# Two expert layers on one core: queries of tokens 128-255 first, indices picked earlier, two table pieces loaded ahead, and sixteen dense tokens scored by gathered rows instead of eight

## What was changed

Four things change. (1) The queries are made in jobs of 128 tokens instead of 256, those of tokens 128 to 255 for all four pieces of the query weights first, then the other tokens; of the four pieces the first is read a second time, since the ring holds three. (2) The indices of tokens 128 to 255 are picked after the second score job instead of the sixth. (3) The first two pieces of table u are loaded during the query stage into buffers of their own, which lie over gather buffers 4 to 7 and the buffers of the spread tokens and the one-hots; the gathers into those buffers and the spreads wait for the score jobs that read them. (4) Sixteen dense tokens instead of eight (144 to 159) are scored by gathered rows: the dense score matmuls have 144 columns instead of 152, and there are 112 groups of gathered u rows per layer instead of 104. With this the order of the dot products on VectorE shifts (`DOTS_BEFORE`: the first 38 groups, of which 12 go to GpSimd, are dotted ahead of the first one-hots, instead of the first 18), and so do the places of the other small jobs.

```diff
@@ -63,13 +63,11 @@
 TD = T - ROW_TOKENS
 GTOK = P // PH
 RGROUPS = ROW_TOKENS // GTOK
-MIXED = GTOK // 2
-MTOPK = TOPK // 2
-MSLOTS = NSEL // MTOPK
+MIXED = GTOK
 TS = TD - MIXED
 SGROUPS = RGROUPS + 1
 ROWS = RGROUPS * TOPK
-SROWS = MTOPK + ROWS
+SROWS = SGROUPS * TOPK
@@ -82,21 +80,13 @@
...
-POOL_ROWS, SUM_LAG = 12, 9
-DOTS_BEFORE, DOTS_NUM, DOTS_DEN = 18, 9, 4
+POOL_ROWS, SUM_LAG = 12, 6
+DOTS_BEFORE, DOTS_NUM, DOTS_DEN = 38, 37, 20
 SPREAD_MIXED, SET_MIXED = 24, 25
-EXP_AFTER, SELECT_AFTER = 20, 22
+EXP_AFTER, SELECT_AFTER = 16, 18
+AHEAD = 2
+QUERY_ORDER = [(1, 0), (1, 1), (1, 2), (1, 3), (0, 1), (0, 2), (0, 3), (0, 0)]
@@ -337,10 +326,12 @@
...
+        ahead_at = a_at[0] - (RING - 4) * D
         XNG = take(2, D)
         oh_at = a_at[0]
         OH = take(4, BATCH, P)
         SELT = take(3, T)
+        UA = [view(ahead_at + n * WSIZE, WSIZE) for n in range(AHEAD)]
@@ -397,9 +388,9 @@
...
-        IDX_AFTER = 5
-        SPREAD_AFTER = [0, 1, 20, 28, 35, 42, 49]
-        IX_SPLIT = [(0, 1), (1, 4), (4, SGROUPS)]
+        IDX_AFTER = 1
+        SPREAD_AFTER = [4, 5, 19, 23, 33, 42, 50]
+        IX_SPLIT = [(0, 4), (4, SGROUPS)]
@@ -991,8 +982,8 @@
...
-                def sub_scores(t, b):
-                    jobs.wait_read(pe, f"pq{2 * t + 1}")
+                def sub_scores(b, t):
+                    jobs.wait_read(pe, f"pq{b}{t}")
                     name = f"sc{b}{t}"
                     ps = begin(name)
                     for j in range(4):
@@ -1000,30 +991,53 @@
                                   KEYS[:, (4 * t + j) * NK:(4 * t + j + 1) * NK], True, True)
                     end(last, name)
 
-                for t in range(4):
-                    if t == 1:
-                        inverse_columns(2)
+                first_query.append(len(loads))
+                query_tiles = {}
+
+                def query_tile(t):
+
                     tile, w = layer_weights("peer_wq_2", t * WSIZE, WSIZE)
-                    w = w.rearrange("p (k n) -> p k n", k=KC)
-                    for j in range(2):
-                        if j == 1:
-                            used_up.append(tile)
-                        channel_job(f"pq{2 * t + j}", w, XG, [j * 256, j * 256 + P],
-                                    ready=(s("x_weighted"), since("x_weighted")) if t == 0 and j == 0 else None)
-                        if t == 0 and j == 0:
-                            added_sums("ls2", 2)
-                        if t:
-                            sub_scores(t - 1, 1 - j)
-                sub_scores(3, 1)
-                sub_scores(3, 0)
+                    return tile, w.rearrange("p (k n) -> p k n", k=KC)
+
+                def queries_of(n):
+
+                    b, t = QUERY_ORDER[n]
+                    if n < 4 or t not in query_tiles:
+                        query_tiles[t] = query_tile(t)
+                    tile, w = query_tiles[t]
+                    ps = begin(f"pq{b}{t}")
+                    for j in range(4):
+                        for k in range(KC):
+                            if n == 0 and j == 0:
+                                pe.wait_ge(s("x_weighted"), since("x_weighted") + k + 1)
+                            last = mm(ps[:, j * P:(j + 1) * P], w[:, k, j * P:(j + 1) * P],
+                                      XG[:, k, b * P:(b + 1) * P], k == 0, k == KC - 1)
+                        if j == 1 and n:
+                            if n == 1:
+                                inverse_columns(2)
+                            sub_scores(*QUERY_ORDER[n - 1])
+                    if n == 0 or n >= 4:
+                        used_up.append(tile)
+                        del query_tiles[t]
+                    end(last, f"pq{b}{t}")
+
+                for n in range(8):
+                    queries_of(n)
+                    if n == 0:
+                        added_sums("ls2", 2)
+                sub_scores(*QUERY_ORDER[7])
                 pe.wait_ge(s("l_normed"), since("l_normed") + 4)
 
                 def expert_scores(q):
 
-                    tile, w = weights(lambda layer: ins["peer_ut_2"][bass.ds(layer * (XQ * P) + q * P, P), :], WSIZE)
+                    if q < AHEAD:
+                        pe.wait_ge(s(f"ahead_in{q}"), since(f"ahead_in{q}") + 16)
+                        w = UA[q]
+                    else:
+                        tile, w = weights(lambda layer: ins["peer_ut_2"][bass.ds(layer * (XQ * P) + q * P, P), :], WSIZE)
                     w = w.rearrange("p (k n) -> p k n", k=KC)
                     for a in range(2):
-                        if a == 1:
+                        if a == 1 and q >= AHEAD:
                             used_up.append(tile)
                         ps = begin(f"u{2 * q + a}", LOWER)
                         for x in range(2):
@@ -1053,7 +1067,7 @@
@@ -1447,24 +1461,20 @@
                     act.activation(SC[:, b, t * 512:(t + 1) * 512], bank(name)[:, :], ACT.Copy,
                                    scale=RC[:, b:b + 1]).then_inc(free(name), 1)
 
-                for t in range(4):
-                    for j in range(2):
-                        m = 2 * t + j
-                        copy_out(f"pq{m}", QP[:, 2 * m:2 * m + 2, :],
-                                 bank(f"pq{m}")[:, :].rearrange("p (a t) -> p a t", a=2))
-                        if t == 1 and j == 0:
-                            act.wait_ge(s("column_ready"), since("column_ready") + 2)
-                        if t:
-                            sub_scores(t - 1, 1 - j)
-                sub_scores(3, 1)
-                sub_scores(3, 0)
+                for n, (b, t) in enumerate(QUERY_ORDER):
+                    copy_out(f"pq{b}{t}", QP[:, 4 * t:4 * t + 4, b * P:(b + 1) * P],
+                             bank(f"pq{b}{t}")[:, :].rearrange("p (a t) -> p a t", a=4))
+                    if n == 1:
+                        act.wait_ge(s("column_ready"), since("column_ready") + 2)
+                    if n:
+                        before_b, before_t = QUERY_ORDER[n - 1]
+                        sub_scores(before_t, before_b)
+                sub_scores(QUERY_ORDER[7][1], QUERY_ORDER[7][0])
@@ -1501,17 +1511,13 @@
 
                 def replicate(g):
 
-                    if g == 2:
-                        act.wait_ge(s("row_summed"), since("row_summed") + MTOPK)
-                    if g > 2:
-                        act.wait_ge(s("rows_used"), since("rows_used") + group_rows(g - 2)[1] - POOL_ROWS)
-                    first, count, fold = (TS, MIXED, MSLOTS) if g == 0 else (TD + (g - 1) * GTOK, GTOK, PH)
-                    own = HT[:, :, first:first + count]
-                    act.activation(XNG[:, g % 2, :].rearrange("p (c t h) -> p c t h", c=KC, h=fold), bc(own.unsqueeze(3), P, KC, count, fold),
+                    if g >= 2:
+                        act.wait_ge(s("rows_used"), since("rows_used") + (g - 1) * TOPK - POOL_ROWS)
+                    own = HT[:, :, TS + g * GTOK:TS + (g + 1) * GTOK]
+                    act.activation(XNG[:, g % 2, :].rearrange("p (c t h) -> p c t h", c=KC, h=PH), bc(own.unsqueeze(3), P, KC, GTOK, PH),
                                    ACT.Copy).then_inc(s("replicated"), 1)
 
                 act.wait_ge(s("l_normed"), since("l_normed") + 4)
-                replicate(0)
 
                 def rows_spread(g):
 
@@ -2193,10 +2199,11 @@
                 inverse(2)
                 dve.wait_ge(s("x_weighted"), since("x_weighted") + KC)
                 for g in range(4):
+                    if g == 2:
+                        inverse_columns(2)
                     dve.tensor_tensor(HT[:, 2 * g:2 * g + 2, :], XG[:, 2 * g:2 * g + 2, :],
                                       bc(rstd[:, 0, :].unsqueeze(1), P, 2, T), ALU.mult
                                       ).then_inc(s("l_normed"), 1)
-                inverse_columns(2)
 
 
                 LOW = -3.0e38
@@ -2337,33 +2344,27 @@
 
                 def pick_indices():
 
-                    ps = reading("ix0")
-                    dve.tensor_tensor(PICK[:, 0:NSEL].rearrange("p (j k) -> p j k", k=MTOPK),
-                                      ps[:, 0:NSEL].rearrange("p (j k) -> p j k", k=MTOPK),
-                                      bc(OWNM.unsqueeze(2), P, MSLOTS, MTOPK), ALU.mult
-                                      ).then_inc(free("ix0"), 1)
-                    for half, (g0, g1) in enumerate(IX_SPLIT[1:], 1):
+                    last_b, last_t = QUERY_ORDER[-1]
+                    jobs.wait_read(dve, f"sc{last_b}{last_t}")
+                    for half, (g0, g1) in enumerate(IX_SPLIT):
                         ps = reading(f"ix{half}")
                         dve.tensor_tensor(
                             PICK[:, g0 * NSEL:g1 * NSEL].rearrange("p (g h k) -> p g h k", h=PH, k=TOPK),
                             ps[:, 0:(g1 - g0) * NSEL].rearrange("p (g h k) -> p g h k", h=PH, k=TOPK),
                             bc(OWN.unsqueeze(1).unsqueeze(3), P, g1 - g0, PH, TOPK), ALU.mult
```

(93 more changed lines are left out.)

## The computation

```python
def peer_ffn(xn, wq, sub_keys, u_tab, v_tab):
    b, s_len, d = xn.shape
    t = b * s_len
    xt = xn.reshape(t, d)
    q = jnp.matmul(xt, wq).astype(jnp.float32).reshape(t, PEER_HEADS, 2, PEER_SUBDIM)
    scores = jnp.einsum('thcd,hcnd->thcn', q, sub_keys.astype(jnp.float32))
    sv, si = lax.top_k(scores, PEER_TOPK)
    cand_s = (sv[:, :, 0, :, None] + sv[:, :, 1, None, :]).reshape(t, PEER_HEADS, PEER_TOPK * PEER_TOPK)
    cand_i = (si[:, :, 0, :, None] * PEER_NKEYS + si[:, :, 1, None, :]).reshape(t, PEER_HEADS, PEER_TOPK * PEER_TOPK)
    best_s, best_p = lax.top_k(cand_s, PEER_TOPK)
    idx = jnp.take_along_axis(cand_i, best_p, axis=-1)
    gate = jax.nn.softmax(best_s, axis=-1)
...
        act = jnp.einsum('td,thkd->thk', xb.astype(jnp.float32), u_tab[ib].astype(jnp.float32))
        wgt = jax.nn.gelu(act) * gb
        return jnp.einsum('thk,thkd->td', wgt, v_tab[ib].astype(jnp.float32))
...
        x = x + mixing_sublayer(xn, w_in[l], ...)
        xn = rms_norm_2(x, norm2_g[l]).astype(x.dtype)
        x = x + peer_ffn(xn, peer_wq[l], peer_keys[l], peer_u[l], peer_v[l]).astype(x.dtype)
```

## Where the time went without the edit

| | |
|---|---|
| time, median of 3 runs | 2136.73 us (2134.16 to 2137.56) |
| the profiled execution: time | 2138.88 us |
| its span, granted clock | 2137.1 us, 0.997 |
| TensorE matmul busy | 2090.6 us (98%) |
| VectorE busy | 1272.1 us (60%) |
| ScalarE busy | 483.1 us (23%) |
| GpSimd busy | 573.4 us (27%) |
| DMA, mean over the span | 289 GB/s, 617.88 MB |
| chain that ended last | PE 66%, DMA 16%, DVE 14%, issue 2%, ACT 2% |

### Its profile

How to read it: one execution, slowest core, us unless ns; L and a number is a source line. 1 busy time by engine, 2 the same in 40 slices (tenths; PEclk the granted TensorE clock), 3 DMA queues, 4 the chain that set the end, 5 groups by cost and what they waited for, 6 DMA issues and landing times.

```text
span 2137.1 us, 32229 instructions
## 1 busy us (share of the span) xinstructions
PE 2090.6 (98%) x13230; PEld 1879.6 (88%) x13230; DVE 1272.1 (60%) x2592; ACT 483.1 (23%) x1116; POOL 573.4 (27%) x452
## 2 busy tenths in 40 slices
PE   9998999999999999999999999999999999999999
PEld 6476788887678999999999998578999999999998
DVE  3876312125546897899444445654898889644444
ACT  3115300002431244443000002241224543100000
POOL 0000000000000175565333331000066655433332
PEclk9999999999999999999999999999999999999999
DMA  9641334344333699999999996324499999999997
GB/s 385 259 165 40 138 118 161 135 160 175 138 119 138 236 395 391 416 416 414 409 409 406 409 402 254 150 99 157 159 369 380 415 417 418 408 409 409 406 409 274
DMA packets 115565, 617.88 MB, mean 289 GB/s; under 512 B 10457, under 2 KB 11993, under 8 KB 96986
## 3 DMA queue, kind: packets, MB, share of 16 engines
q1 hardware_dynamic: 57402, 403.78, 47.9%
q0 software_dynamic: 57728, 209.94, 25.0%
q10 hardware_dynamic: 288, 2.10, 0.3%
HBM read 614.62 MB, written 1.15 MB: 288 GB/s over the span
## 4 chain that ended last, share of the span: by engine, by line
PE 66%; DMA 16%; DVE 14%; issue 2%; ACT 2%; SPq 0%; DVEq 0%; ACTq 0%
PE psum L465 64%; DMA arena<-in_peer_v 11%; DMA arena<-in_peer_u,small 4%; DVE arena L2281 3%; DVE arena L2290 2%; PE psum L525 1%; DVE arena L2218 1%; DVE arena L2216 1%; DVE arena L2308 1%; DVE arena L2245 1%; ACT arena L1490 1%; DMA arena<-in_w_mod 1%; DVE arena L2221 1%; DVE arena L2253 0%; DVE arena L2259 0%
## 5 line engine op out<-in xcount | busy, mean ns | idle before, releaser
L465 PE MATMUL psum<-arena 128*128 128x160 f32 (+5 forms) x6390 | 980.0, 315 | 22.0 <-DMA arena<-in_peer_v 10.8
L465 PEld LDWEIGHTS psum<-arena 128*128 128x128 f32 (+1 forms) x6390 | 900.8, 190 | 83.1 <-issue 27.6
L465 PE MATMUL psum<-HT,arena 128*128 128x152 f32 (+1 forms) x5472 | 844.6, 314 | 3.7 <-ACT HT L1311 3.2
L465 PEld LDWEIGHTS psum<-HT,arena 128*128 128x128 f32 x5472 | 793.6, 190 | 41.2 <-issue 5.7
L2333 DVE SCALAR_TENSOR_TENSOR arena<-arena,small 128x1024 f32<-128x1024 f32 x180 | 231.3, 1285 | 298.7 <-DMA arena<-in_peer_v,small 298.7
L2496 POOL DMA_INDIRECT arena<-in_peer_u,small x208 | 273.3, 1314 | 238.5 <-DVE small L2281 145.2
L2496 POOL DMA_INDIRECT arena<-in_peer_v,small x192 | 215.3, 1122 | 359.4 <-PE psum L465 238.7
L2281 DVE CUSTOM_DVE_ANT_0 arena<-arena 128x1024 f32<-128x1024 f32 x184 | 218.4, 1221 | 23.0 <-DMA arena<-in_peer_u,small 22.8
L2507 POOL TENSOR_TENSOR arena<-arena 128x512 f32<-128x512 f32 x12 | 15.5, 1289 | 725.9 <-ACT arena L1343 725.6
L465 PE MATMUL psum<-arena,HT 128*128 128x384 f32 (+3 forms) x544 | 193.1, 511 | 0.5 <-DVE HT L1951 0.5
L465 PEld LDWEIGHTS psum<-arena,HT 128*128 128x128 f32 x544 | 102.8, 191 | 81.3 <-issue 32.5
(11 more groups left out here) (261 smaller groups left out, 1128.9 us busy)
## 6 DMA issues: line engine op xcount, KB each, us to landing
arena<-in_peer_ut SPq DMA_DIRECT2D x64, 2048.0 KB, 10.6
arena<-in_peer_v SPq DMA_DIRECT2D x64, 2048.0 KB, 18.1
arena<-in_w_in SPq DMA_DIRECT2D x16, 1536.0 KB, 6.3
arena<-in_w_up SPq DMA_DIRECT2D x11, 2048.0 KB, 7.4
arena<-in_peer_wq SPq DMA_DIRECT2D x8, 2048.0 KB, 7.2
arena<-in_w_mod SPq DMA_DIRECT2D x6, 2048.0 KB, 13.9
arena<-in_w_out SPq DMA_DIRECT2D x6, 2048.0 KB, 7.3
arena<-in_w_down SPq DMA_DIRECT2D x11, 1024.0 KB, 4.9
```

Source lines behind the costliest of these rows:

```text
L465: return pe.matmul(o, a, b, start=start, stop=stop, skip_group_check=True)
```

## Measured

New time over old: 1.0200, so slower.

The changed kernel takes 2179.35 us (2177.94 to 2180.32), the kernel before 2137.12 us: a ratio of 1.0200, with a 95% interval of 1.0182 to 1.0218. It is 42 us slower.

A forecast was written before the change was run, and what follows sets the result against it. TensorE and the DMA were both taken as limits: per layer TensorE gains 13 us and the DMA 8, less part of a 5 us one-hot wait, leaving 6 to 7 us, 13 in all: 2124 us, range 2110 to 2139.

The forecast's parts named there:

- A score matmul of 144 columns saves 7 ns, 14 us per layer: Score stage, TensorE: 144 instead of 152 columns saves 7 ns on each of 2048 matmuls, 14 us per layer.
- Queries in jobs of 128 columns are about even: Query stage, TensorE: twice as many matmuls of 128 columns at 110 ns, against 222 ns now; 1 us lost per layer.
- The rival that priced them at 133 ns, 12 us per layer: Query stage: 128-column matmuls cost 133 ns, 12 us per layer, one-hot wait eats the rest; 2145 us; chance of slower 0.17.
- The gathers start 17 us earlier: Before the score stage's full stretch: tokens 128-255 first and the earlier index pick start gathers some 17 us sooner.
- This fills 8 us of idle DMA: Before the full stretch: the earlier gathers use DMA time not full until then, gaining about 8 us per layer.
- The bytes of the full stretch stay as they are: Full DMA stretch: eight more gathers add 4.2 MB per layer, two table pieces moved to the query stage remove 4.2 MB.
- TensorE waits about 5 us per layer for the first one-hots: Score stage: 24 dot products instead of four precede the one-hots and TensorE arrives earlier, so it waits about 5 us per layer.
- Of that wait the DMA uses part for gathers: Score stage: while TensorE waits about 5 us per layer for the one-hots, the DMA uses part of that for gathers.

## Review

### Why the prediction was wrong

It said 13 us faster; the kernel became 42 us slower. The main cause is one number of the schedule: 24 dot products on VectorE, instead of four, between the gates (the softmax over the chosen experts) and the first one-hots, from which TensorE builds the weight matrix. They stop TensorE for 31 us in each layer. This part alone, put into the kernel before, made it 47 us slower (2138 to 2185 us); with it taken out of the changed kernel (18 groups ahead of the one-hots again) the ratio fell from 1.020 to 1.0105, some 20 us. What remained is a second cause, the DMA: with the bytes of sixteen gathers per layer halved on top of that (the scores of those rows are then left out), the ratio fell to 1.0018, another 19 us. So of the 42 us about 20 come back with the stop, about 19 with the bytes, and some 4 are left. The shares hold in this order only: alone, in the kernel before, the 24 dot products cost 47 us, more than the whole loss. Behind the stop TensorE of the changed kernel is busy without a break (166.45 of 166.45 us from 870 to 1036 us), so the DMA's cost shows only once the stop is gone.

Point by point:

- *A score matmul of 144 columns saves 7 ns, 14 us per layer.* Nearly right. The group went from 543.7 to 520.3 us, 5.7 ns each, or 11.7 us per layer, the slower stretch around the stop included.
- *Queries in jobs of 128 columns are about even.* Right. The 1024 new matmuls of 128 columns added 113.2 us to their group (113.2 to 226.4), 110.5 ns each; the 512 of 256 columns that went away had taken 113.2 us. The rival that priced them at 133 ns, 12 us per layer, falls.
- *The gathers start 17 us earlier.* Right: the first one was issued at 715.4 us instead of 733.7.
- *This fills 8 us of idle DMA.* Wrong. From the first score job to 780 us the DMA's share was 0.84 before and 0.81 after. The first score jobs read the pieces loaded ahead and so freed no slot of the table ring, and the table queue stood for TensorE at first (from 700 to 720 us the share fell from 0.58 to 0.40); and until the searches end the gathers go no faster than GpSimd multiplies: behind the first two its products followed each other every 3.5 us or more (6.8 us where they waited for a step of VectorE's searches), and a buffer of the ring of eight comes free only behind its product. An earlier start moves that pace; it doesn't raise it. The windows from the first score job to 780 us, before and after (us, busy us and instructions of PE, PEld, DVE, ACT, POOL, then clock, DMA share, GB/s):

```profile
701.74:780.00 78.26, 78.26 (x613) 78.26 (x612) 69.36 (x263) 22.56 (x42) 33.96 (x24) 1.00 0.84 323
702.00:780.00 78.00, 77.96 (x640) 77.74 (x638) 74.79 (x272) 25.69 (x48) 47.75 (x31) 1.00 0.81 306
```

- *The bytes of the full stretch stay as they are* (the second reading of a query piece, 2.1 MB, was put at nothing). Wrong as a sum. Per layer 6.3 MB more were moved (627.20 against 614.62 MB read from HBM over the span). Of these the changed kernel had moved only about 2.8 MB between 640 and 780 us, in the query stage and the searches (200 GB/s x 62 us and 306 GB/s x 78 us, against 133 x 61.7 and 323 x 78.3). The other 3.5 MB, an estimated 8.5 us at 413 GB/s, fell into the stretch in which the DMA is full. With the stop gone (18 groups again), TensorE's 11.7 us were worth nothing: the score stage was as long as before (314.7 against 315.4 us) and the value stage, whose work is unchanged, 8 us longer. That the score stage went by the bytes is shown by halving those of sixteen gathers: it shrank to 307.5 us.
- *TensorE waits about 5 us per layer for the first one-hots.* This is the term that failed, by a factor of six: 30.9 and 31.7 us in the two layers. The wait was seen and mis-sized, in two parts. First, 5 us do not follow from the prediction's own price of 1.23 us: 20 dot products more are 24.6 us, VectorE's first dot product came 18.3 us sooner (780.48 instead of 798.76 us), and TensorE, which had waited 1.4 us for its first gate tile before, stopped 4.4 us sooner, one score job ahead of that tile (at 807.0 instead of 811.4 us); that is an estimated 12 us. Second, waits for rows were put at nothing: the 24 took 48.5 us, 29.5 us of their own length and 18.7 us of waiting for gathered rows. Eight buffers were ahead; the rest had to be gathered through a DMA that also fed TensorE (from 785 to 806 us 3.44 of the 7.65 MB that it moved were table pieces). When only 12 stood there, the stop was 8.3 us: 1.9 us for each one fewer. The first part is enough for a long stop: with 24 in front in the kernel before, where the searches end no sooner, only 6.8 us were waits for rows and TensorE stopped for 29.5 us.
- *Of that wait the DMA uses part for gathers.* Right, and more than part: all through the stop (807 to 838 us) its share was 1.02. What was lost lies behind the stop: VectorE made no dot product from 832 to 852 us, first for the one-hots and then for the first gate tile, so the ring of gathered rows stayed full (GpSimd's next gather waited 18.3 us for a buffer), and TensorE had only begun to free table pieces. From 838 to 854 us the share was 0.24, an estimated 12 us of full DMA lost.

How a wait for VectorE became a stop of TensorE: ScalarE has the scaling of the one-hots in its queue ahead of the activations that empty the score jobs' PSUM banks and ahead of the replication of the next tokens. It stood there for 40.3 us. Four score jobs (791 to 807 us) ran on into their four banks, then nothing. The trace named the replication as what TensorE waited for; with that spread moved five jobs later the stop was 29.8 instead of 30.9 us, now on a PSUM bank. The change also moved the first one-hots up in ScalarE's queue, from the 24th to the 20th score job (`SELECT_AFTER`). No run moved that alone; in the kernel before they stayed at the 24th, and 24 dot products stopped TensorE there too, for 29.5 us. By the order of the jobs it can bring the stop forward by about one score job of 4 us, as the first gate tile, which needs the one-hots, stands behind the 25th. The Trainium skill, in "PSUM — Partial Sum Buffer" (Engine vs sequencer instructions), says of ScalarE, VectorE and GpSimd that their queues "are strict FIFO"; the trace agrees for ScalarE: no ScalarE work of a later place ran in the 40.3 us.

The DMA as a common limit: the table pieces are issued from SyncE and the gathers from GpSimd, and together they stay at 400 to 418 GB/s wherever the share is 1.01 or more. The Trainium skill, in "DMA: Bandwidth & Descriptors" (Issuing engines are not separate DMA queues), says that DMAs of all issuing engines run on the same 16 DMA engines and interleave; the trace agrees: from 785 to 806 us the gathers moved 4.18 MB and the table pieces 3.44 MB side by side, and halving the bytes of sixteen gathers gave 19 us back with not one instruction fewer.

What stays open: a schedule without either stop or gap was not found here. With 26 groups ahead of the one-hots there was still a stop of 8.3 us and then a DMA share of 0.91, and the ratio was 1.0094. And with the bytes halved the kernel was still not faster than before, since the value stage stayed 8 us longer (301 us) than in the kernel before. The DMA is full in that stage in every run (share 1.00 to 1.01, 399 to 401 GB/s), so its length goes with the bytes left for it: 117 MB before, 121 MB with 18 groups, halved or not. With 18 groups the last score dot products ran 18 us into the value stage, against 3 us in the kernel before, and when it began only one of its gathers of 0.52 MB had been issued, against six. So this loss probably belongs to that order of dot products and not to the two causes above; no run took it away.

### What to carry to other kernels

Price work that waits for data by the pace of the data, not only by the length of the instruction: 24 dot products of 1.23 us, 29.5 us by themselves, took 48.5 us, because 18.7 us were waits for rows. And count what stands ahead of a result that another engine needs: 20 instructions more were enough for the stop. Where two engines are both at their limit, a cut on one of them is worth only what the other one gives up as well; count all bytes of the full stretch, also those that an "early" load brings in elsewhere. And a wait of one engine spreads through the queue of another: ask what else stands behind the waiting instruction, and don't take the releaser that the trace names for the cause before it has been moved.

### What the runs showed of the hardware that was not expected

The stop cost a little more than its length. Behind the pause of 30.9 us the first 32 score matmuls took 5.47 us, and behind one of 3.7 us ahead of it 5.55 us, against 4.09 us for the 32 of a later score job:

```profile
784.91 5.55 PE L456 MATMUL psum<-HT,arena 128*128 128x144 f32 x32
...
839.68 5.47 PE L456 MATMUL psum<-HT,arena 128*128 128x144 f32 x32
...
847.00 4.09 PE L456 MATMUL psum<-HT,arena 128*128 128x144 f32 x32
```

The granted clock was 0.85 and 0.72 in the two windows from 780 to 860 us and 1.00 around them, and in the first 4 us behind the stop (838 to 842 us), with TensorE busy again, it was 0.50, then 0.94 and from 846 us 1.00: after it had stood still, TensorE ran these matmuls in part at the lower of its two levels (1.2 and 2.4 GHz). It is 1.4 us each time, small beside the stop. The Trainium skill, in "TensorE: Matmul & The Clock Gate" (Part 1), says that a gate passes fewer clock pulses when the engine has been idle; the trace agrees.
